# A hybrid pooling and neighbourhood-attention layer: ada_t blocks taken one by one, the first weight unit split in halves, modulation turns moved one channel tile ahead

## The chip, the cores and the metric

The kernel runs on 8 cores of one Trainium2 chip, four on each of two dies. Every core runs the same program on its own columns of the latent grid, with no traffic between cores. The metric is the device time in microseconds of the slowest core.

## The reference

One layer of a diffusion backbone, in fp32: x (1 x 1024 x 1024) latent tokens on a 16 x 64 grid, ctx (256 x 1024) context tokens, c and c_ctx conditioning vectors.

```
mod   = silu(c)     @ ada_w + ada_b   -> sh1, s1, g1, sh2, s2, g2        (6 x 1024)
mod_c = silu(c_ctx) @ ada_w + ada_b
h  = rmsnorm(x,   norm1_g) * (1 + s1)  + sh1
hc = rmsnorm(ctx, norm1_g) * (1 + cs1) + csh1
z = h @ w_in  -> u_pool, q, k, v, gate_pool, gate_na;   zc = hc @ w_in[k, v columns]
q, k: rmsnorm per head, axial rotary; 8 x 16 window attention + context keys, one softmax
pool: centred means over 2, 4, 8, 16 positions minus the token, per-group linear, scale
merged = sigmoid(gate_pool) * (pool @ w_branch_pool) + sigmoid(gate_na) * (na @ w_branch_na)
x1 = x + g1 * (merged @ w_out)
out = x1 + g2 * (relu(h2 @ w1)^2 @ w2),   h2 = rmsnorm(x1, norm2_g) * (1 + s2) + sh2
```

## The kernel before

A core owns 8 of the 64 grid columns (128 tokens) and holds 384 latent tokens (its own and the neighbours' for the windows) and the 256 context tokens, 640 in all, as five token tiles of 128 (T = 640, LAT = 384). Channels lie on partitions: xT has eight channel tiles of 128, k = 0 to 7 (KD = 8).

**Split products.** fp32 products are made of three fp32r ones (lines 494 to 496): each operand is its rounded part (hi) and the rest (lo), and hi x hi, lo x hi and hi x lo are summed in PSUM. Weights come in *units* of 128 x 1024 (512 KB). For each one ScalarE writes w_hi (line 856) and VectorE w_lo = raw - w_hi over the raw tile (line 1048). Both walk the units in their order by a function split_to(n), which works off all units up to n; TensorE waits in unit_ready for the semaphore lo_done. Units 0 to 3 are U_K, 4 to 7 U_Q, 8 to 11 U_V; for K, Q, V and P a unit holds two channel tiles of 512 output columns. U_K + i is used for channel tiles 2i and 2i + 1.

**Modulation vectors.** The shift and scale of the first norm come from sixteen ada_t blocks of 512 KB, two for each channel tile (shift and scale). The function ada1 (line 540) makes 16 fp32 products for a tile, which the profile shows as 32 instructions of line 551; turn_ada1 (line 556) turns the row that ScalarE has copied out (copy_row, line 867) into a column on all partitions (line 559); VectorE adds the bias and forms the gain (modulate, lines 1089 and 1093). The other four vectors come from 32 ada_r blocks, 512 KB each, which VectorE sums (sum_to, line 1068) and GpSimd loads through its own queue into a ring of four, each load waiting for the sum that frees its place; the first four wait until two channel tiles are rounded (h_done).

**The first stage, where the change lies.** TensorE: the sums of squares (line 571), ada1 for tile 0, the five diagonal products that spread 1/rms over all partitions (line 577, which wait for VectorE's diag, line 1112), turn 0, ada1 for tile 1, and then the K stage (narrow(U_K, ...), line 503): for each channel tile k five token tiles of three products, into five banks. `before(k)` stands ahead of a channel tile and `between(k)` ahead of its token tile 1. ScalarE: the first unit's w_hi, copy_row(0), the copy of 1/rms to rms_inv (line 879), then per tile k: a weight unit for k = 2, 4, 6, the modulation of xT in a latent and a context part (SPANS, line 886), copy_row(k + 1). VectorE: the first unit's w_lo, modulate(0), normalise (xT times rms_inv, line 1116), then per tile k: normalise(k + 1), a weight unit's w_lo for even k from 2 on, hi_h and lo_h (lines 1130 to 1137), modulate(k + 1), and some sums (R_SUMMED). Every engine works off its list in order, so an instruction that waits holds up all behind it. After the K stage come the Q stage (eight groups of three products), and the V stage, whose first unit's w_lo stands on VectorE behind the last Q units, three sums and the reductions of K's squares (line 1153).

**SP's queue** carries all other loads, in this order: c, eight xT tiles, the first part of the constants, t0, t1, U_K, t2 to t7, U_K + 1, t8 to t10, U_K + 2, t11 to t13, U_K + 3, t14, t15, then U_Q to U_V and the rest. t8 and later wait until the block eight before is used (ada_t_used); U_Q to U_Q + 3 lie in the places of t8 to t11 and wait for their use. All later units wait for w_used, the unit that had their place.

## Time and profile before

| what | value |
| --- | --- |
| median of three runs | 325.83 us (322.67 to 327.88) |
| the profiled execution | 326.56 us |
| its span, slowest core (core 2) | 324.6 us |
| spans of the eight cores | 318.4 to 324.6 us |
| busy: TensorE, VectorE, ScalarE, GpSimd | 90%, 78%, 57%, 13% |
| bytes moved, mean rate | 90.37 MB, 278 GB/s |
| mean granted clock of TensorE, core 2 | 0.879 of full speed |

All times inside an execution are counted from the first instruction of the core. The span is shorter than the execution's time by what lies around it. Busy shares are means over stages with different limits, so the sections below look at the first 100 us alone. A row's "idle before" is the time its engine stood still ahead of it, with what ended that. The granted clock is given in parts of 2.4 GHz.

### The profile page before, as it was taken

To read this page: it belongs to the slowest core of one execution; us is meant where nothing else is said; L and a number is where in the kernel's file an instruction comes from. 1 tells how busy PE (TensorE), PEld (TensorE's weight loads), DVE (VectorE), ACT (ScalarE), POOL (GpSimd) and SP (SyncE) were. 2 spreads that over 40 slices of the span, in tenths; PEclk is the share of its full clock that TensorE was granted. 3 is DMA by queue.
4 is the path that set the end of the run, shared out by engine and by line. 5 is a ranking of instruction groups with operands and counts; after the bars stand their busy time and mean duration, and the time that the engine had idled before them with its cause. 6 is when DMAs were issued, how large, how long until landed. Compare 5 with 4: busy or idle time off the path is not lost.

```text
span 324.6 us, 4230 instructions; the slowest of 8 cores (318.4 to 324.6 us)
## 1 busy us (share of the span) xinstructions
PE 290.6 (90%) x1544; PEld 235.7 (73%) x1544; DVE 254.6 (78%) x370; ACT 185.9 (57%) x254; POOL 42.6 (13%) x72
## 2 busy tenths in 40 slices
PE   0888968888999999999969998989999799996995
PEld 1776746676888899776747875878888688875783
DVE  0756586889998557989948988769999989867882
ACT  5524333465214663756727955755896688668930
POOL 2002011010111203988000000000110000000000
PEclk9959999998888888888886888856899999997999
DMA  6999999999984668998999981785999999999901
GB/s 162 298 348 335 337 322 308 330 339 327 343 288 145 211 239 249 287 327 290 306 302 349 281 264 69 181 339 161 330 304 331 354 338 334 315 317 356 355 2 65
DMA packets 25592, 90.37 MB, mean 278 GB/s; under 512 B 3042, under 2 KB 3170, under 8 KB 25572
## 3 DMA queue, kind: packets, MB, share of 16 engines
q1 hardware_dynamic: 20452, 71.76, 67.7%
q0 software_dynamic: 5120, 18.35, 17.3%
q8 instruction: 12, 0.20, 0.2%
q14 instruction: 8, 0.07, 0.1%
HBM read 89.58 MB, written 0.52 MB: 278 GB/s over the span
## 4 chain that ended last, share of the span: by engine, by line
PE 45%; DMA 20%; DVE 19%; POOL 7%; issue 5%; SPq 2%; ACT 1%; DVEq 0%; POOLq 0%; ACTq 0%
DMA raw<-in_units 14%; PE ps L494 11%; PE ps L495 11%; PE ps L496 11%; DVE w_lo L1048 10%; DVE acc L1068 4%; DMA raw<-in_ada_t 3%; DMA bias<-in_bias 3%; POOL win L439 2%; PE ps L551 2%; PE ps L649 1%; PE ps L650 1%; PE ps L648 1%; POOL up L432 1%; PE ps L784 1%
## 5 line engine op out<-in xcount | busy, mean ns | idle before, releaser
L1048 DVE TENSOR_TENSOR w_lo<-raw,w_hi 128x1024 fp32r<-128x1024 f32 x112 | 132.4, 1229 | 17.1 <-ACT w_hi L856 16.9
L856 ACT ACTIVATE w_hi<-raw 128x1024 fp32r<-128x1024 f32 x112 | 114.4, 1057 | 34.5 <-DMA raw<-in_units 23.7
L494 PE MATMUL ps<-w_hi,hi_h 128*128 128x512 f32 x88 | 37.6, 428 | 9.5 <-DVE lo_h L1137 6.6
L1068 DVE SCALAR_TENSOR_TENSOR acc<-ada_r,c_silu,acc 128x1024 f32<-128x1024 f32 x30 | 39.2, 1306 | 3.7 <-DMA ada_r<-in_ada_r 2.3
L456 POOL DMA_DIRECT2D ada_r<-in_ada_r x32 | 17.3, 540 | 183.7 <-DVE acc L1068 141.9
L495 PE MATMUL ps<-w_hi,lo_h 128*128 128x512 f32 x88 | 36.1, 411 | 0.0
L496 PE MATMUL ps<-w_lo,hi_h 128*128 128x512 f32 x88 | 36.1, 410 | 0.0
L494 PE MATMUL ps<-w_hi,aT_hi 128*128 128x512 f32 x64 | 26.3, 411 | 4.9 <-DVE aT_lo L1364 3.1
L494 PEld LDWEIGHTS ps<-w_hi,hi_h 128*128 128x128 f32 x88 | 17.8, 202 | 15.2 <-DVE lo_h L1137 5.6
L494 PE MATMUL ps<-w_hi,h_hi 128*128 128x512 f32 x64 | 27.2, 425 | 1.0 <-issue 1.0
L495 PE MATMUL ps<-w_hi,h_lo 128*128 128x512 f32 x64 | 26.8, 419 | 0.0
L496 PE MATMUL ps<-w_lo,h_hi 128*128 128x512 f32 x64 | 26.6, 416 | 0.0
L496 PE MATMUL ps<-w_lo,aT_hi 128*128 128x512 f32 x64 | 25.4, 397 | 0.0
L495 PE MATMUL ps<-w_hi,aT_lo 128*128 128x512 f32 x64 | 25.4, 397 | 0.0
L496 PEld LDWEIGHTS ps<-w_lo,hi_h 128*128 128x128 f32 x88 | 17.7, 202 | 3.7
L495 PEld LDWEIGHTS ps<-w_hi,lo_h 128*128 128x128 f32 x88 | 17.8, 202 | 3.0
L494 PEld LDWEIGHTS ps<-w_hi,aT_hi 128*128 128x128 f32 x64 | 12.4, 194 | 8.6 <-DVE aT_lo L1364 3.5
L494 PEld LDWEIGHTS ps<-w_hi,h_hi 128*128 128x128 f32 x64 | 13.2, 206 | 4.1 <-issue 1.4
L494 PE MATMUL ps<-w_hi,own_hi 128*128 128x512 f32 x32 | 15.3, 477 | 0.5 <-ACT gate L959 0.5
L496 PEld LDWEIGHTS ps<-w_lo,h_hi 128*128 128x128 f32 x64 | 13.2, 207 | 2.9
L886 ACT ACTIVATE xT<-xT,mod,gain 128x384 f32<-128x384 f32 (+1 forms) x16 | 9.6, 647 | 9.9 <-DVE gain L1093 9.2
L495 PEld LDWEIGHTS ps<-w_hi,h_lo 128*128 128x128 f32 x64 | 13.2, 207 | 2.7
(190 smaller groups left out, 499.6 us busy)
## 6 DMA issues: line engine op xcount, KB each, us to landing
raw<-in_units SPq DMA_DIRECT2D x112, 512.0 KB, 13.2
ada_r<-in_ada_r POOLq DMA_DIRECT2D x32, 512.0 KB, 9.8
raw<-in_ada_t SPq DMA_DIRECT2D x8, 512.0 KB, 12.4
ada_t<-in_ada_t SPq DMA_DIRECT2D x8, 512.0 KB, 16.2
xT<-in_xT SPq DMA_DIRECT2D x8, 320.0 KB, 7.9
bias<-in_bias POOLq DMA_DIRECT2D x8, 192.0 KB, 5.8
pack<-in_pack SPq DMA_DIRECT2D x1, 771.0 KB, 30.7
xn<-in_x SPq DMA_DIRECT2D x1, 512.0 KB, 5.3
```

Of the source, the lines that this page charges most:

```text
L432: own.done(TT(u[:, r, c], u[:, r, c], halo[:, n:n + 1].to_broadcast([P, c.stop - c.start]), ALU.mult))
L439: own.link(TT(win[b][:, :, i0:i1], src[:, :, i0 - step:i1 - step], src[:, :, i0 + step:i1 + step], ALU.add))
L456: pool.dma_start(ada_r[next_r % ADA_RING][:], a["ada_r"][next_r]).then_inc(d_r[next_r % ADA_RING], 16)
L494: mm(o, xh, wh, start=first, stop=False)
L495: mm(o, xl, wh, start=False, stop=False)
L496: return mm(o, xh, wl, start=False, stop=last)
L551: last = mm(bank[ADA_BANKS[k % 3]][group * C_PAD:(group + 1) * C_PAD, 0:P], c_silu[:, e, :], ada_t[(2 * k + m) % T_RING][:, e * P:(e + 1) ...
L648: mm(o, w_hi[t_hi][:, w], hi_h[:, k, x], start=(k == 0), stop=False)
L856: fn(w_hi[hi_slot(split)][:], raw[s][:], ACT.Copy).then_inc(hi_done, 1)
L886: fn(xT[:, k, x], xT[:, k, x], ACT.Identity, bias=mod1[:, k, c:c + 1], scale=gain1[:, k, c:c + 1]).then_inc(h_full, 1)
L1048: TT(w_lo[s][:], raw[s][:], w_hi[hi_slot(split)][:].bitcast(F32), ALU.subtract).then_inc(lo_done, 1)
L1068: ins = STT(out=acc[:, m, :], in0=src, scalar=c_silu[:, k, 0:1], in1=acc[:, m, :], op0=ALU.mult, op1=ALU.add)
```

## The change

Four edits, all in the first 60 us of the program.

1. The ada_t blocks of tile 0 are used one after the other (ada1_first): eight products for t0 once it has landed, then eight for t1. Before, both were waited for ahead of all sixteen. Each still counts up ada_t_used.
2. The first weight unit is rounded in halves. ScalarE no longer does it ahead of copy_row(0); it copies the latent part of rms_inv, then w_hi's first half (channel tile 0), then the context part of rms_inv; the second half comes behind the modulation of tile 0. VectorE makes w_lo's first half behind modulate(0) and its second behind normalise(1). TensorE waits for first_lo ahead of channel tile 0 and for the whole unit ahead of channel tile 1.
3. VectorE normalises the latent part of tile 0 as soon as its part of rms_inv is copied, ahead of modulate(0), and the context part behind w_lo's first half.
4. The order on TensorE in the K stage: turn 3 to turn 7 are run ahead of channel tiles 2 to 6 instead of behind the first token tile of these, and ada1 for tiles 4 to 7 behind the first token tile of channel tiles 2 to 5 instead of ahead of channel tiles 3 to 6. ada1(3) stands behind token tile 2 of channel tile 1; turns 1 and 2 stay where they were, and ada1(2) stays ahead of channel tile 1.

```diff
--- before.py
+++ after.py
@@ -300,6 +300,7 @@
     lo_done = sem("lo_done")
     w_used = sem("w_used")
     ada_t_used = sem("ada_t_used")
+    first_hi, first_lo = sem("first_hi"), sem("first_lo")
     ada_r_used = sem("ada_r_used")
 
     sig_done, silu_done = sem("sig_done"), sem("silu_done")
@@ -510,11 +511,13 @@
                     w = slice(e * HALF, (e + 1) * HALF)
                     if before:
                         before(k)
-                    if e == 0:
+                    if u == U_K and e == 0:
+                        pe.wait_ge(first_lo, 1)
+                    elif u == U_K or e == 0:
                         unit_ready(u)
                     for t, b in zip(tiles, banks):
-                        if between and t == 1:
-                            between(k)
+                        if between:
+                            between(k, t)
                         if h_wait and k == 0 and t == 0:
                             pe.wait_ge(h_lat_done, 1)
                         elif h_wait and t == (BLOCKS if k == 0 else 0):
@@ -553,6 +556,15 @@
                         if e == KD - 1:
                             last.then_inc(ada_t_used, 1)
 
+        def ada1_first(m):
+
+            pe.wait_ge(d_t[m], 16)
+            for e in range(KD):
+                group = 2 * m + e % 2
+                last = mm(bank[ADA_BANKS[0]][group * C_PAD:(group + 1) * C_PAD, 0:P], c_silu[:, e, :],
+                          ada_t[m][:, e * P:(e + 1) * P], start=(e < 2), stop=(e >= KD - 2))
+            last.then_inc(ada_t_used, 1)
+
         def turn_ada1(k):
 
             pe.wait_ge(row_copied, k + 1)
@@ -570,7 +582,8 @@
         for t in range(NT):
             last = mm(bank[SSQ_BANK][:, t:t + 1], xsum[:, t * P:(t + 1) * P], ones[:, 0:1], start=True, stop=True)
         last.then_inc(ssq_ps, 1)
-        ada1((0,))
+        ada1_first(0)
+        ada1_first(1)
 
         for t in range(NT):
             pe.wait_ge(diag_ready, t + 1)
@@ -579,19 +592,25 @@
         turn_ada1(0)
         ada1((1,))
 
-        def ada_before(k):
-
-            if 1 <= k < KD - 1:
-                ada1((k + 1,))
-
-        def turn_between(k):
-
-            if k < KD - 1:
+        def before_tile(k):
+
+            if k == 1:
+                ada1((2,))
+            elif 2 <= k < KD - 1:
                 turn_ada1(k + 1)
 
+        def between_tiles(k, t):
+
+            if k < 2 and t == 1:
+                turn_ada1(k + 1)
+            if k == 1 and t == 3:
+                ada1((3,))
+            elif 2 <= k < KD - 2 and t == 1:
+                ada1((k + 2,))
+
 
         pe.wait_ge(rb_copied, 1)
-        narrow(U_K, range(NT), range(NT), h_wait=True, before=ada_before, between=turn_between)
+        narrow(U_K, range(NT), range(NT), h_wait=True, before=before_tile, between=between_tiles)
         narrow(U_Q, (1,), (5,))
 
         def turn_k(pairs):
@@ -873,10 +892,12 @@
             fn(xsq[:, k % 2, :] if k else xsum[:, :], xT[:, k, :], ACT.Square).then_inc(sq_done, 1)
         act.wait_ge(ms_ready, 1)
         fn(rt[:, 0:NT], ms[:, 0:NT], ACT.Sqrt).then_inc(root_done, 1)
-        split_to(U_K + 1)
         copy_row(0)
         act.wait_ge(rb_ps, 1)
-        fn(rms_inv[:, :], flat[:, 0:T], ACT.Copy).then_inc(rb_copied, 1)
+        fn(rms_inv[:, 0:LAT], flat[:, 0:LAT], ACT.Copy).then_inc(rb_copied, 1)
+        act.wait_ge(d_w[slot(U_K)], 16)
+        fn(w_hi[hi_slot(U_K)][:, 0:HALF], raw[slot(U_K)][:, 0:HALF], ACT.Copy).then_inc(first_hi, 1)
+        fn(rms_inv[:, LAT:T], flat[:, LAT:T], ACT.Copy).then_inc(rb_copied, 1)
         for k in range(KD):
             if k >= 2:
                 split_to(U_K + k // 2 + 1)
@@ -885,6 +906,9 @@
                 act.wait_ge(xr_done, k + 2 if k else n + 1)
                 fn(xT[:, k, x], xT[:, k, x], ACT.Identity, bias=mod1[:, k, c:c + 1],
                    scale=gain1[:, k, c:c + 1]).then_inc(h_full, 1)
+            if k == 0:
+                fn(w_hi[hi_slot(U_K)][:, HALF:D], raw[slot(U_K)][:, HALF:D], ACT.Copy).then_inc(hi_done, 1)
+                split = U_K + 1
             if k < KD - 1:
                 copy_row(k + 1)
             if k == KD - 2:
@@ -1112,13 +1136,23 @@
             TS(diag[:, t, :], ident[:, :], rs[:, t:t + 1], None, ALU.mult).then_inc(diag_ready, 1)
 
         def normalise(k):
-            for x, c in (SPANS if k == 0 else ((slice(0, T), 0),)):
-                TT(xT[:, k, x], xT[:, k, x], rms_inv[:, x], ALU.mult).then_inc(xr_done, 1)
-
-        split_to(U_K + 1)
+            TT(xT[:, k, :], xT[:, k, :], rms_inv[:, :], ALU.mult).then_inc(xr_done, 1)
+
+        def normalise_first(n):
+            x, c = SPANS[n]
+            dve.wait_ge(rb_copied, n + 1)
+            TT(xT[:, 0, x], xT[:, 0, x], rms_inv[:, x], ALU.mult).then_inc(xr_done, 1)
+
+        def first_low(n):
+            x, s = slice(n * HALF, (n + 1) * HALF), slot(U_K)
+            dve.wait_ge((first_hi, hi_done)[n], 1)
+            TT(w_lo[s][:, x], raw[s][:, x], w_hi[hi_slot(U_K)][:, x].bitcast(F32), ALU.subtract)\
+                .then_inc((first_lo, lo_done)[n], 1)
+
+        normalise_first(0)
         modulate(0)
-        dve.wait_ge(rb_copied, 1)
-        normalise(0)
+        first_low(0)
+        normalise_first(1)
         for k in range(KD):
             if 1 <= k < KD - 1:
                 normalise(k + 1)
@@ -1137,6 +1171,8 @@
             TT(lo_h[:, k, x], xT[:, k, x], hi_h[:, k, x].bitcast(F32), ALU.subtract).then_inc(h_done, 1)
             if k == 0:
                 normalise(1)
+                first_low(1)
+                split = U_K + 1
             if k < KD - 1:
                 modulate(k + 1)
             if k >= KD - 2:
```

## Rows read from the trace of the kernel before

**Rows 1.** The page: busy us (share); TensorE and DMA by slice of 8.1 us.

```profile
PE 290.6 (90%) x1544; PEld 235.7 (73%) x1544; DVE 254.6 (78%) x370; ACT 185.9 (57%) x254; POOL 42.6 (13%) x72
...
PE   0888968888999999999969998989999799996995
...
DMA  6999999999984668998999981785999999999901
```

**Rows 2.** Chain of waits, first 100 us: start us, us, what.

```profile
7.45 10.95 DMA raw<-in_ada_t
...
18.53 1.94 PE ps L551 x32
20.47 2.45 PE ps L577 x10
...
41.24 24.52 DMA raw<-in_units
...
65.78 1.07 ACT w_hi L856
...
76.91 0.55 PE ps L494
```

**Rows 3.** Stretches (first, last of six): length, busy PE PEld DVE ACT POOL, PEclk, DMA, GB/s.

```profile
8.00:20.00 12.00, 9.62 (x74) 9.10 (x76) 7.87 (x18) 4.65 (x8) 0.00 (x0) 0.91 0.99 315
...
60.00:66.00 6.00, 3.90 (x20) 2.96 (x17) 4.67 (x8) 2.76 (x5) 0.53 (x1) 1.00 1.01 333
```

**Rows 4.** Core 2, TensorE: waits in 26 to 77 us, then its timeline.

```profile
PE ps L494 <- DVE lo_h L1137: 6.6, 5, 2.2
...
26.17 0.47 PE L494 MATMUL ps<-w_hi,hi_h 128*128 128x512 f32 x1 [1.30 <-DVE lo_h L1132]
...
42.99 0.50 PE L494 MATMUL ps<-w_hi,hi_h 128*128 128x512 f32 x1 [2.17 <-DVE lo_h L1137]
...
48.96 0.47 PE L494 MATMUL ps<-w_hi,hi_h 128*128 128x512 f32 x1 [1.03 <-DVE lo_h L1137]
...
55.07 0.50 PE L494 MATMUL ps<-w_hi,hi_h 128*128 128x512 f32 x1 [1.22 <-DVE lo_h L1137]
...
58.94 1.08 PE L551 MATMUL ps<-ada_t,c_silu 128*32 128x128 f32 x32
...
66.13 0.50 PE L494 MATMUL ps<-w_hi,hi_h 128*128 128x512 f32 x1 [1.22 <-DVE lo_h L1137]
```

**Rows 5.** Timeline of VectorE, core 2.

```profile
39.66 1.28 DVE L1068 SCALAR_TENSOR_TENSOR acc<-ada_r,c_silu,acc 128x1024 f32<-128x1024 f32 x1 [2.30 <-DMA ada_r<-in_ada_r]
...
62.12 0.16 DVE L1089 TENSOR_TENSOR mod<-ps,pack 128x4 f32<-128x4 f32 x1 [1.23 <-PE ps L559]
...
66.87 1.23 DVE L1048 TENSOR_TENSOR w_lo<-raw,w_hi 128x1024 fp32r<-128x1024 f32 x1 [0.80 <-ACT w_hi L856]
```

**Rows 6.** SP's issues; time to landing at 31.7 (t13) and 36.9 us (t15).

```profile
31.12 0.99 SPq L369 DMA_DIRECT2D ada_t<-in_ada_t  x2
...
35.99 1.04 SPq L369 DMA_DIRECT2D ada_t<-in_ada_t  x2
...
ada_t<-in_ada_t SPq DMA_DIRECT2D x1, 512.0 KB, 18.1
...
ada_t<-in_ada_t SPq DMA_DIRECT2D x1, 512.0 KB, 22.3
```

**Rows 7.** DMA queues from 55 to 58 us: packets, MB, share of 16 engines.

```profile
q1 hardware_dynamic: 192, 0.70, 72.6%
q0 software_dynamic: 67, 0.26, 25.6%
```

**Rows 8.** Core 1: TensorE timeline and stretch after it; core 2: 213 to 218 us.

```profile
66.98 0.79 PE L494 MATMUL ps<-w_hi,hi_h 128*128 128x512 f32 x1 [2.44 <-DVE lo_h L1137]
...
67.00:70.30 3.30, 3.30 (x8) 2.65 (x9) 3.30 (x3) 2.12 (x2) 0.53 (x1) 0.54 1.01 323
...
213.00:218.00 5.00, 3.99 (x15) 3.33 (x16) 3.33 (x12) 3.31 (x7) 0.00 (x0) 0.50 0.94 386
```

## The prediction

> **What bounds the kernel now.** The page comes first: TensorE is busy 90% of the span, and the line of DMA shares reads 9 or more from the second slice to the twelfth, about 8 to 97 us [rows 1]. The profiled execution took 326.56 us for a span of 324.6 us, 1.96 us around it; it lies 0.73 us above the 325.83 us median of the three runs, which spread from 322.67 to 327.88.
>
> The chain of waits tells which of the two it is while the change's stage runs [rows 2]. It goes over the second ada_t block, landing at 18.40, the block products of channel tile 0, the diagonal products, and the first K-stage products at 26.17; then it leaves TensorE for SP at 41.24, where a weight unit (U_Q + 1) is issued that lands 24.52 us later, at 65.76. From there it runs over ScalarE and VectorE to 76.91, the first product of the V stage, and TensorE's line on the page reads 9 in each of the ten slices from 81 to 162 us [rows 1]. So the V stage starts where it does because of a transfer. The table by stretches says why that transfer takes 24.52 us: from 8 to 66 us all six rows have a DMA share between 0.99 and 1.01 (first and last shown) [rows 3]. The engines are full; a transfer issued earlier only waits longer in its queue. The page's 78% of VectorE and the 90% of TensorE are bounds of other stages.
>
> TensorE's own list shows the gaps that the change can reach [rows 4]: five waits for lo_h, 6.6 us together, 2.17 of it ahead of channel tile 3, and the 1.30 us ahead of 26.17. VectorE's list shows what stands behind the largest [rows 5]: at 39.66 its first sum waited 2.30 us for a landing ada_r block, and the normalising, rounding and subtracting of tile 3 stand behind that sum in VectorE's order.
>
> **The change part by part.** I call the ada_t blocks t0 to t15 (two for each channel tile), "blocks of tile k" the 32 block products of L551 for it, "turn k" the product of L559, and "group k" the 15 products of the K stage for channel tile k.
>
> *Start.* Blocks of tile 0 are run t0 first, then t1. Now all 32 wait for t1 and take 1.94 us [rows 2]; afterwards up to half, 0.97 us, lies ahead of 18.40 if t0 has landed by then (nothing if not). The diagonal products follow the sooner by so much. The half-size copies (1.07 us whole [rows 2], so about 0.55 us a half) change places with other copies; on the way to the first product one half copy of w_hi and one half w_lo are left where whole ones were. The whole ones lay under the diagonal products; the halves lie partly open, which I price between 0 and 0.6 us and take at 0.1, since rms_inv's second part and the two parts of xT have to run there in any case. First product: 0.9 us earlier, near 25.3. No matmul, no transfer and no byte is added or taken away; one semaphore wait more on TensorE costs nothing that a row shows.
>
> *What that is worth.* Group 3 needs the rounded tile 3, which stands behind the sum at 39.66, which waits for an ada_r block. Its four first loads are issued once tile 1 is rounded, at 30.6 now, and nothing in the change moves that by more than some tenths. So group 3 starts at 43.0 again [rows 4], and the 0.9 us becomes a longer wait ahead of it: 3.1 us where 2.17 stood. Worth zero.
>
> *Turns one tile ahead.* From group 2 on, turn k + 1 is run before group k instead of after its first three products (0.8 us), and blocks of tile k + 2 stand after those three, a whole group earlier than now. VectorE then goes from tile k to k + 1 without waiting for TensorE: the 0.8 us and the semaphore's way fall out of each step, about 1.1 us for tiles 4 and 5. Groups 4 and 5 could start near 47.9 and 53.5 where they start at 48.96 and 55.07 [rows 4].
>
> *What is late next.* Blocks of a tile need their ada_t blocks. t13 is issued near 31.6 and lands 18.1 us later, at 49.7; t15 is issued near 36.5 and lands 22.3 us later, at 58.8 [rows 6]. Now the blocks of tile 7 run at 58.94 [rows 4], 0.1 us behind that landing: nobody sees the wait. In the changed order they stand inside group 5 after its first three products, near 54.4, and TensorE waits there 4.4 us with 12 products of group 5 queued behind. SP issues t14 and t15 some 2 us earlier, which in a full queue brings nothing. So: 58.8, blocks 1.08, the 12 products 3.0 (12 of the 15 between 55.07 and 58.94), turn 7, and VectorE has its result at 63.1 where it has it at 62.12 now [rows 5]. The step meant to be earlier is 1.0 us later.
>
> *The other queue.* GpSimd's ada_r loads are released by VectorE's sums. Four of them, released at 46 to 58 us now, move 1.4 to 3.6 us ahead as tiles 4 to 6 do. Between 55 and 58 us the software queue has 25.6% of the engines' time and the hardware queue 72.6% [rows 7]; in full stretches the two are near half and half. Filled up, that dip costs the weights 24% of 3 us, 0.75 us: t15 then lands near 59.5, and U_Q + 1 near 66.5. Bounds: 0, if no load moves, and 1.5 us, one whole block of 0.52 MB at the 333 GB/s of [rows 3]; the dip is the nearest row, so 0.75. Turn 7's result comes at 63.9, and tile 7 is ready 4.0 us after it as now (62.12 to 66.13), at 67.9. VectorE then takes w_lo of U_Q + 1, which it takes at 66.87 now [rows 5]; its chain from there to the V stage (three sums, reductions, four w_lo) is the same work in the same order, so the V stage starts 1.0 us later. By the Trainium skill (DMA: Bandwidth & Descriptors, Queues, rings and completion order) each DMA engine takes turns between the queues that have work, a packet each; by that rule every ada_r block sent ahead costs the weights its full time while both wait, and the sum would be the upper bound, 1.5.
>
> *The clock.* The two waits, 3.1 us ahead of group 3 and 4.4 to 5.1 us in group 5, are longer than any now in this stage. On core 1 a wait of 2.44 us ahead of 66.98 was followed by a granted clock of 0.54 from 67.0 to 70.3, the lower level of 1.2 GHz, while 2.17 us on core 2 was followed by none [rows 8]. What runs at half speed directly behind t15 delays turn 7: between 0 and 1.7 us (half of the 3.3 us of that row). The planned wait is nearer to the row that fell, but part of the low stretch can pass while TensorE still waits: I take 1.0. A fall at group 3 costs nothing, because group 5 waits for t15 anyway.
>
> **Sum.** 0 (start) + 0 (groups 4 and 5) + 1.0 (t15 and its place) + 1.0 (clock) = +2.0 us on 326.56, 328.6 us; set against the median, 0.73 lower, 327.8 us. It counts as no change: 2% is 6.5 us, about what a measurement of this kernel can tell.
>
> **The rivals.**
> 1. *The landings follow the issues.* If the queue is not what holds U_Q + 1, its landing moves with its issue, from 41.24 to about 36.5 (end of the blocks of tile 4), 4.7 us. Against it: six stretches of full DMA share [rows 3], and 24.52 us for what would take 1.6 alone. For it: only that VectorE and TensorE do have gaps. 326.56 - 4.7 = 321.9, or 321.1 on the median: within 2%. Chance 0.16.
> 2. *All gaps go.* The five waits and the 0.9 us of the start, 7.5 us, reach the V stage. That needs the ada_r landing at 39.6 and t15 to be earlier as well. 319.1, or 318.3: faster by over 2%, just. Chance 0.10.
> 3. *Slower by a long half-speed stretch.* The place is group 5. If the clock falls in the wait for t15 and stays low as in the stretch at 213 to 218 us, where it read 0.50 with TensorE busy 3.99 of 5.00 us [rows 8], all of the blocks of tile 7, the 12 products, group 6, group 7 and the Q stage run at half speed, over 10 us of products. That adds 3.9 us at turn 7 instead of 1.0, and 2 us or more at the Q stage's end, which then passes VectorE as what the V stage waits for. With the 1.0 it is +7 us: 333.6, or 332.8, slower by 2%. It decides from about 2 us of delay behind turn 7's slack on. Against it: on core 1 the stretch ended after 3.3 us. By the Trainium skill (TensorE: Matmul & The Clock Gate, Part 1) the low level is the default and activity lifts it; by this rule the low stretch would end by itself in group 5, which speaks for the 1.0. Chance 0.14.
>
> **Chances and range.** The forecast has 0.60. Faster by over 2% is most of rival 2: 0.08. Slower by over 2% is the upper half of rival 3: 0.08. The rest, 0.84, is within 2%. The forecast's own range runs from 0 to 1.7 us of clock and 0 to 1.5 us of queue around 327.8, with the spread of the runs before (2 to 3 us each way): 324.5 to 331. The range reaches down to rival 1 and ends at 321.0 and 331.5.
>
> **What the changed kernel's profile would show.** Right: first K product near 25.3; group 3 still near 43, with a wait of 3 us ahead; the longest TensorE wait of the stage, 4 to 5 us, ahead of L551 and ended by an in_ada_t transfer near 59; V stage's first product at 77.5 to 79.5; DMA share 1.0 from 8 to 66. Wrong: a landing of t15 well before 58 (then the engines were not full, or the software queue took less), group 7 before 65, or a V stage before 75. It would also be wrong if the later stages (waits for the bias transfers) move by more than the V stage does.

## The result, and the profile of the changed kernel

The changed kernel took 325.65 us (median of 20 executions, 324.62 to 327.40), the kernel before 328.92 us (20 executions, 322.67 to 333.42). The ratio of after to before is 1.005, 95% interval 1.0031 to 1.0069: about 1.6 us slower, and no change by the 2% that this measurement can tell. The medians stand the other way round because 13 of the 20 executions of before took 327.6 us or more, as executions do in which a die has a lower clock, and the ratio leaves such slow ones out. In a repetition on another chip the ratio was 1.0071 (1.0016 to 1.0127).

The profiled execution of after took 324.77 us, its span 322.7 us on core 4. From the page of after (busy us, share, instructions; then TensorE, granted clock and DMA share by slice of 8.07 us):

```profile
PE 281.7 (87%) x1544; PEld 224.8 (70%) x1544; DVE 253.5 (79%) x371; ACT 185.6 (58%) x256; POOL 44.8 (14%) x72
...
PE   1797997799999999997909998989969999987995
...
PEclk9957999599999999999967999859998999997999
...
DMA  7999999999989799997999971998999999999801
```

TensorE has the same 1,544 instructions in 281.7 us instead of 290.6 [rows 1], and yet the kernel is not faster. The saved 8.9 us are not the change's: they go with the granted clock (0.931 over core 4 here, 0.879 over core 2 before), to which the last part of this text returns. In the DMA line the start is as full as it was [rows 1].

The chain of waits of after, core 4, 30 to 82 us (start us, us, what):

```profile
37.05 21.37 DMA ada_t<-in_ada_t
...
58.55 1.93 PE ps L554 x32
...
65.29 0.17 DVE mod L1113
...
65.57 1.22 DVE w_lo L1072
...
69.16 1.22 DVE w_lo L1072
...
75.04 2.97 DVE ssq L1189 x5
...
78.01 1.14 DVE w_lo L1072
79.19 0.50 PE ps L495
```

Where the chain of before left TensorE for the transfer of a weight unit [rows 2], it now leaves for an ada_t block: t15, landing at 58.4. Behind it stand the block products of tile 7, turn 7, its result on VectorE at 65.29 (62.12 before [rows 5]) and VectorE's long list up to the V stage's first product at 79.19 (76.91 before [rows 2]). The timelines of after, core 4, show the wait itself, TensorE first and VectorE in the last two rows (start us, us, engine, line, operation, idle before it and what ended that):

```profile
26.67 0.77 PE L495 MATMUL ps<-w_hi,hi_h 128*128 128x512 f32 x1 [2.21 <-DVE lo_h L1166]
...
43.53 0.50 PE L495 MATMUL ps<-w_hi,hi_h 128*128 128x512 f32 x1 [0.28 <-DVE lo_h L1171]
...
58.55 1.93 PE L554 MATMUL ps<-ada_t,c_silu 128*32 128x128 f32 x32 [3.61 <-DMA ada_t<-in_ada_t]
...
60.41 0.80 PE L495 MATMUL ps<-w_hi,hi_h 128*128 128x512 f32 x1
...
40.20 1.28 DVE L1092 SCALAR_TENSOR_TENSOR acc<-ada_r,c_silu,acc 128x1024 f32<-128x1024 f32 x1 [1.47 <-DMA ada_r<-in_ada_r]
...
65.29 0.16 DVE L1113 TENSOR_TENSOR mod<-ps,pack 128x4 f32<-128x4 f32 x1 [6.48 <-PE ps L571]
```

TensorE stood 3.61 us and ran the blocks in 1.93 us, where the full clock takes 1.08 [rows 4]. The table by stretches of the same core (length, busy PE PEld DVE ACT POOL, granted clock, DMA share, GB/s) shows the granted clock there, 0.50 (the lower level of 1.2 GHz) from 58.5 to 64.1 us:

```profile
50.00:60.00 10.00, 5.92 (x61) 4.66 (x57) 8.09 (x12) 2.79 (x5) 1.58 (x3) 0.86 0.99 318
58.50:64.10 5.60, 5.55 (x41) 4.43 (x42) 0.32 (x1) 1.33 (x2) 0.00 (x0) 0.50 0.99 321
66.00:77.00 11.00, 10.48 (x47) 8.35 (x46) 10.97 (x13) 7.93 (x12) 1.59 (x3) 1.00 0.99 313
```

I use one number per core below, "**V ready**": the end of the w_lo that the V stage's first product waits for. Before, its median over the eight cores was 76.5 us (75.9 to 77.1); after, 79.0 (76.0 to 80.0). The eight cores of after are eight trials of the same program, and V ready follows the wait for t15: core 1 waited 0.5 us and was ready at 75.95, core 3 waited 1.8 and was ready at 76.66, and the six that waited 2.4 to 4.3 us were ready between 78.8 and 80.0. The order is not strict: core 0, the latest at 80.03, waited 2.64 us, and then ran all of tile 7's blocks and the 12 products at the lower clock.

### The profile page after: what moved, and what is told of

Its sections match the earlier page's. It is cut to its first block, busy times and chain, and to the rows that moved or that the text cites. A ratio compares the mean times of both kernels' runs of the same rounds, so it can differ in the third digit from the quotient of the medians.

```text
span 322.7 us, 4233 instructions; the slowest of 8 cores (311.0 to 322.7 us)
## 1 busy us (share of the span) xinstructions
PE 281.7 (87%) x1544; PEld 224.8 (70%) x1544; DVE 253.5 (79%) x371; ACT 185.6 (58%) x256; POOL 44.8 (14%) x72
## 4 chain that ended last, share of the span: by engine, by line
PE 37%; DMA 27%; DVE 20%; POOL 8%; issue 4%; ACT 2%; SPq 2%; ACTq 0%; DVEq 0%; POOLq 0%
DVE w_lo L1072 11%; DMA raw<-in_units 10%; PE ps L495 9%; PE ps L496 8%; PE ps L497 8%; DMA ada_t<-in_ada_t 7%; DMA bias<-in_bias 4%; DVE acc L1092 3%; DMA xT<-in_xT 3%; DMA ada_r<-in_ada_r 3%; POOL win L440 2%; POOL win L436 1%; PE ps L803 1%; PE ps L669 1%; PE ps L668 1%
## 5 line engine op out<-in xcount | busy, mean ns | idle before, releaser
L1072 DVE TENSOR_TENSOR w_lo<-raw,w_hi 128x1024 fp32r<-128x1024 f32 x111 | 131.0, 1227 | 9.3 <-ACT w_hi L875 9.2
L1092 DVE SCALAR_TENSOR_TENSOR acc<-ada_r,c_silu,acc 128x1024 f32<-128x1024 f32 x30 | 38.4, 1280 | 6.4 <-DMA ada_r<-in_ada_r 5.4
L495 PE MATMUL ps<-w_hi,h_hi 128*128 128x512 f32 x64 | 26.3, 411 | 1.0 <-issue 1.0
L497 PE MATMUL ps<-w_lo,aT_hi 128*128 128x512 f32 x64 | 26.3, 411 | 0.0
L496 PE MATMUL ps<-w_hi,aT_lo 128*128 128x512 f32 x64 | 26.3, 410 | 0.0
L496 PE MATMUL ps<-w_hi,h_lo 128*128 128x512 f32 x64 | 25.9, 404 | 0.0
L976 ACT ACTIVATE prob<-ps,nmax 128x640 f32<-128x640 f32 x8 | 6.4, 795 | 18.0 <-DVE nmax L1274 18.0
L495 PE MATMUL ps<-w_hi,own_hi 128*128 128x512 f32 x32 | 14.2, 443 | 2.5 <-DVE w_lo L1072 1.9
L497 PEld LDWEIGHTS ps<-w_lo,aT_hi 128*128 128x128 f32 x64 | 12.7, 199 | 2.9
## 6 DMA issues: line engine op xcount, KB each, us to landing
pack<-in_pack SPq DMA_DIRECT2D x1, 771.0 KB, 30.9
```

The costliest lines, as they stand in the source:

```text
L495: mm(o, xh, wh, start=first, stop=False)
L496: mm(o, xl, wh, start=False, stop=False)
L497: return mm(o, xh, wl, start=False, stop=last)
L976: fn(prob[:, n, :], flat[:, x0:x0 + T], ACT.Exp, bias=nmax[:, n:n + 1], accum_out=den[:, h:h + 1]).then_inc(exp_done, 1)
L1072: TT(w_lo[s][:], raw[s][:], w_hi[hi_slot(split)][:].bitcast(F32), ALU.subtract).then_inc(lo_done, 1)
L1092: ins = STT(out=acc[:, m, :], in0=src, scalar=c_silu[:, k, 0:1], in1=acc[:, m, :], op0=ALU.mult, op1=ALU.add)
```

## How the runs are read

Each execution lists span and mean granted clock of all eight cores, and the clock differs more from run to run than these kernels do. So beside the ratio I take all cores whose mean clock lies in the same band and compare the medians of their spans: in the band from 0.93 up, the 88 cores of before on the chip of experiments 1 to 4 (chip A) and the 114 on that of 5 to 7 (chip B) both have 316.6 us; experiment 8 and a repetition of 4 ran on a third, chip C. On chip B the changed kernel has 317.4 us in that band (74 cores), 0.8 more than before. In the first comparison, on another chip, it has 320.7 (159 cores). Of before only the profiled execution has its clocks on record there, at 0.88, so no band of that comparison can be set against another, and how much of the 3.3 us between the two chips is the chip's is not known. Of the executions of before on chip B seven had every core at 0.925 or more, with a median of 321.83 us; of the changed kernel three had, at 322.57, 323.53 and 325.22: 1.7 us more by their medians.

V ready comes from one profile for each kernel. The kernel before was profiled once, ahead of the experiments and not beside them, and the changed kernel's own two profiles are 2.1 us apart (79.0 and 76.9). A difference of a microsecond in V ready between two profiles is therefore not shown to be the kernels'; what the profiles do show is which wait stands where, and how the cores of one execution differ.

## The experiments

The diffs below are shortened to the lines that matter; where sums of ada_r move, the loads on GpSimd (load_r) move with them.

**1. The start alone, `e1_start`.** Edits 1 to 3 with the K stage's order of before:

```diff
 def before_tile(k):
-    if k == 1: ada1((2,))
-    elif 2 <= k < KD - 1: turn_ada1(k + 1)
+    if 1 <= k < KD - 1: ada1((k + 1,))
 def between_tiles(k, t):
-    if k < 2 and t == 1: turn_ada1(k + 1)
-    if k == 1 and t == 3: ada1((3,))
-    elif 2 <= k < KD - 2 and t == 1: ada1((k + 2,))
+    if k < KD - 1 and t == 1: turn_ada1(k + 1)
```

> The changed kernel with TensorE's old order in the K stage: only the ada_t blocks taken one by one, the first unit in halves and the split normalising are left of the change. Theory (the V stage starts when the full DMA engines deliver, and the order edit is what costs): no transfer wait ahead of the ada_t block products in the K stage, group 3 near 43 to 44.5 us, V stage's first product near 77, ratio to before 0.998 to 1.002. Rival 1 (landings follow issues): the 0.9 us of the start reach the V stage, 76, ratio 0.997. Rival 2 (the start edits are what made the changed kernel 0.5% slower): ratio 1.004 or more, V stage near 79.

Measured: V ready 76.6 (before 76.5). No core waited for t15. The first K products lay between 25.0 and 26.6, with a median of 25.7 (before 25.5 to 26.7, median 26.2), and group 3 at 42.4 to 44.4: on core 0 of this run it waited 2.66 us at 42.68. Ratio 1.013 (0.995 to 1.030), too wide to say anything; the spans by clock band are 316.2 against 316.6, 323.1 against 322.4, 328.3 against 327.4. The start edits are worth nothing, in either direction, that these runs can tell.

**2. The order alone, `e2_order`.** The kernel before with edit 4 only:

```diff
-    ada_before: 1 <= k < KD - 1: ada1((k + 1,));  turn_between at t == 1: turn_ada1(k + 1)
+    before_tile: k == 1: ada1((2,));  2 <= k < KD - 1: turn_ada1(k + 1)
+    between_tiles: k < 2, t == 1: turn_ada1(k + 1);  k == 1, t == 3: ada1((3,));  2 <= k < KD - 2, t == 1: ada1((k + 2,))
```

> The kernel before with the new order of turns and ada_t block products alone; the start is the old one. Theory: the same wait for an ada_t transfer inside group 5 as in the changed kernel, 3 to 5 us, V stage's first product near 79, ratio 1.003 to 1.007. Rival 2 (the start edits cost): no such loss, ratio 1.000, V stage near 77. On the clock: if the waits in this stage are what keeps TensorE from the 0.81 level later, this kernel's clocks are 0.93 or more as in the changed kernel, and those of the start-only kernel can fall to 0.88.

Measured: V ready from 74.6 to 79.8, median 76.2. The wait is there on seven of the eight cores, but its length is not the same, 0.3 to 4.3 us: t15 landed between 56 and 60 us. Totals of waits, cores 4 and 5 (the line waits for what: us in total, times, longest), between 50 and 80 us, and in the attention stage:

```profile
PE ps L551 <- DMA ada_t<-in_ada_t: 1.1, 1, 1.1
...
PE ps L690 <- DVE naT L1255: 3.4, 1, 3.4
...
PE ps L551 <- DMA ada_t<-in_ada_t: 6.1, 2, 4.3
...
PE ps L690 <- DVE naT L1255: 8.8, 1, 8.8
```

Core 4 waited 1.1 us for t15, was ready at 74.7 and had a span of 306.6 us; core 5 waited 4.3 us, was ready at 79.8 and had 319.6 us. The five cores that waited 1.1 us or less were ready at 75.4 on the median, the three that waited 3 us or more at 76.4, 77.7 and 79.8. So the order by itself gains about a microsecond where the wait is short and loses up to 3 us where it is long. The expected 79 on all cores missed that, and with 76.2 against the 76.6 of experiment 1 on the same chip the order cost nothing there on the median. Ratio 0.996 (0.985 to 1.007); by clock band 318.4 against 316.6, 323.4 against 322.4, 329.9 against 327.4: 1 to 2.5 us longer in each. The two readings do not quite agree: the ratio can't tell a loss from a gain, and the bands (106 cores) lean to a loss.

**3. All but the last turn, `e3_late7`.** The changed kernel with the blocks and the turn of tile 7 back in their old place, so that no product of group 5 is queued behind t15 (groups 6 and 7 still are):

```diff
-    elif 2 <= k < KD - 1: turn_ada1(k + 1)
+    elif 2 <= k < KD - 2: turn_ada1(k + 1)
+    elif k == KD - 2: ada1((KD - 1,))          # turn 7 behind the first token tile of 6
-    elif 2 <= k < KD - 2 and t == 1: ada1((k + 2,))
+    elif 2 <= k < KD - 3 and t == 1: ada1((k + 2,))
```

> The changed kernel, but the block products of channel tile 7 stand ahead of group 6 and turn 7 behind group 6's first token tile, as before the change; tiles 3 to 6 stay one ahead. Theory (what costs is that TensorE waits for t15 with 12 products of group 5 queued behind): the wait for t15 is shorter, 1 to 3 us, and covers no product; V stage's first product between 77 and 78, ratio 1.000 to 1.003, so 1 to 1.5 us ahead of the changed kernel. Rival 3 (the ada_r loads sent ahead delay the weights, whatever TensorE's order for tile 7): V stage stays near 79, ratio 1.005.

Measured: V ready 76.4 on the median (77 to 78 expected), 75.6 to 77.2; waits for t15 of 0 to 2.45 us, with no product of group 5 behind. The changed kernel itself was not run on this chip, and the order alone had 76.2 here, so what this edit gains at the V stage stays open. Ratio 1.015 (1.005 to 1.025), but by clock band 316.9 against 316.6, 322.2 against 322.4, 327.6 against 327.4: no difference. The ratio takes its runs from the mixed clocks of this chip, and its place above 1 is not explained by anything in the trace.

**4. t15 sooner, `e4_t15_first` and `e4_again`.** The changed kernel with t14 and t15 ahead of U_K + 3 in SP's queue:

```diff
-        load_unit(U_K + 3)
         load_t(2)
+        load_unit(U_K + 3)
```

> The changed kernel with SP issuing t14 and t15 ahead of weight unit U_K + 3, which is used first in group 6. Theory (full engines work a queue off in order, so a transfer lands one block time, 1.5 us or with the other queue's share up to 3 us, earlier when one is taken from ahead of it): t15 lands near 56.5 where it landed at 58.4 to 59.9, and the V stage starts 1.5 to 2.5 us earlier than in the changed kernel, near 77, ratio 0.999 to 1.002. Rival 4 (not t15 but U_Q + 1's landing holds the V stage): t15 earlier, V stage still near 79.

> The changed kernel with only t14 and t15 ahead of U_K + 3, a second time, since the first set gave no interval for it. V stage's first unit ready at 75 to 76 (median of eight cores), 1 us ahead of the kernel before and 1 to 2 us ahead of the changed kernel. Theory: that much arrives at the end, ratio 0.995 to 1.000. Rival (U_K + 3 is late now): wait for w_lo ahead of group 6, V stage at 77 or later, ratio 1.004 or above.

Measured: t15 landed at 53.3 to 56.3 (median 54.7), the waits for it were 0 to 2.8 us, V ready was 75.5 (74.9 to 77.2), a microsecond ahead of the kernel before. U_K + 3, now behind it in the queue, landed at 57.6 on the median where it had 51.9 before. On chip C V ready was 76.2, later than the 75 to 76 expected, U_K + 3 landed at 58.3, and the ratio was 1.0072 (1.0015 to 1.0128), above the expected 1.000 and where the rival put it. By clock band 315.2 against 316.6, 321.3 against 322.4, 327.0 against 327.4 on chip A; 322.8 against 322.8 and 327.6 against 328.0 on chip C. Sending t15 sooner shortens the wait for it and makes another load late; the gain over the kernel before is 0.4 to 1.4 us in the bands of chip A, 0 and 0.4 in those of chip C.

**5. The changed kernel once more, `after_again`,** on chip B.

> The changed kernel itself, on the chip of the runs that it is compared with here. The start-only kernel had its V stage's first unit ready at 76.6 us (median of eight cores) on the earlier chip, the order-only kernel at 76.2, the changed kernel in its first profile, on another chip, at 79.0. Theory (t15's landing inside group 5): 78 to 79 again on cores where TensorE waits 2 us or more for t15, 76 where it lands early; what differs from the order-only kernel is how late t15 lands, not the program. Rival (the two edits add up to something that neither does alone): 79 on every core whatever t15 does. On the clock: if the 0.81 level is the chip's doing and not the program's, it appears here as it did in the other kernels; if the waits of the changed order keep it away, all cores read 0.93 or more as in the 20 runs of the first comparison.

Measured: V ready 76.9 (75.0 to 78.6), half a microsecond behind the kernel before where the first comparison had 2.5. Core 2 waited 3.24 us for t15 and was ready at 78.61, core 4 waited 0.51 and was ready at 74.96. The pattern is the same with smaller waits (0.5 to 3.2 us; t15 landed at 57.9 on the median, 59.2 in the first comparison). Ratio as told above.

**6. Without the other queue, `e5_r_behind_k` and `e6_r_half`.** Both have the edit of 4 and move loads and sums of ada_r out of the K stage, all of them or half:

```diff
-R_SUMMED = (0, 0, 1, 2, 4, 5, 6, 7)
+R_SUMMED = (0, 0, 0, 0, 0, 0, 0, 0)        # half: (0, 0, 0, 0, 1, 2, 3, 4)
-        pool.wait_ge(h_done, 2)
+        pool.wait_ge(h_done, 8)            # half: 3
-        sum_to(8)    sum_to(10)    sum_to(10 + t)    sum_to(14)
+        sum_to(0)    sum_to(2)     sum_to(2 + t)     sum_to(8)     # half: 4, 6, 6 + t, 12
```

> The changed kernel with t14 and t15 ahead of U_K + 3, and with all ada_r loads and sums taken out of the K and Q stages: the first loads wait until all eight channel tiles are rounded, the sums stand later (4 by the end of V, 8 and 16 in the P stage instead of 12, 14 and 16). Theory (the DMA engines are full up to the V stage and the ada_r queue takes up to half of them): group 3 no longer waits for a sum and starts near 39.5, t15 lands near 45, no wait for it, and the V stage's first unit is ready between 69 and 72 instead of 75.5 to 79. The sums pushed into the P stage cost VectorE 5 us at a time when it has 8 us of slack between 100 and 120, so most of 4 to 6 us should arrive: ratio 0.980 to 0.995. Rival (landings follow issues, the software queue does not matter): V stage at 74 or later. Rival (VectorE's sums are the bound later): V stage early, P or gate stage with waits of 5 us or more for w_lo, ratio 1.00 or above.

> As the kernel before it in this list, but half way: the first ada_r loads wait for three rounded channel tiles instead of two, the sums by the end of the K stage are 4 instead of 8, then 8 by the end of V, 12 and 16 in the P stage. Theory: group 3 no longer waits for a sum (near 39.5), t15 lands 3 us earlier than with all sums in place, V stage's first unit ready between 72 and 74; ratio 0.985 to 0.998. Rival as above: V stage at 75 or later.

With no ada_r block landing ahead of 66 us, t15 lands at 44.8 to 46.0, the waits of the K stage are gone and V ready is 68.3 (66.5 to 71.5), 8 us ahead of the kernel before. With half it is 71.0. The edit takes two things away at once, the loads from the queues and the sums from VectorE (eight and four of them, 1.28 us each); these runs don't separate what each is worth. And the times are 338.05 us, ratio 1.045 (1.036 to 1.054) where 0.980 to 0.995 was expected and the rival had said 1.00 or above, and a ratio of 1.014 (1.007 to 1.022); in the band from 0.93 up 322.5 and 321.2 us against 316.6. Core 3 with all of them moved, by stretches:

```profile
26.00:66.00 40.00, 39.65 (x333) 31.12 (x334) 26.41 (x48) 18.74 (x32) 2.26 (x4) 0.96 0.99 322
120.00:140.00 20.00, 4.74 (x12) 3.65 (x12) 11.05 (x10) 0.00 (x0) 6.97 (x9) 0.51 0.83 294
```

Its waits between 66 and 185 us:

```profile
PE ps L495 <- DVE w_lo L1072: 23.6, 2, 22.2
DVE acc L1092 <- DMA ada_r<-in_ada_r: 17.9, 8, 8.2
```

TensorE worked 39.65 of 40 us in the K stage, and 4.74 of 20 from 120 on: VectorE's sums now waited for their blocks in a later stage, and the w_lo that TensorE needs stood behind them. The same two lines of core 3 with half of them moved, 66 to 170 us:

```profile
DVE acc L1092 <- DMA ada_r<-in_ada_r: 12.1, 5, 5.9
PE ps L495 <- DVE w_lo L1072: 10.7, 2, 9.6
```

**7. Both mends, `e7_both`.** Experiments 3 and 4 in one kernel.

```diff
 # e4_t15_first, and in the K stage the lines of e3_late7
+            elif k == KD - 2:
+                ada1((KD - 1,))
```

> The two mendings of the first set together: block products and turn of channel tile 7 at their old places, and t14, t15 issued ahead of U_K + 3. Theory: t15 lands near 57 and no product waits behind it, so nothing of the changed kernel's loss is left; the V stage's first unit is ready at 75.0 to 76.0, no earlier than with the new issue order alone, because from there U_Q + 1's landing holds it. Ratio 0.996 to 1.001. Rival (TensorE's order for tile 7 still counts): 74.5 or earlier.

Measured: V ready 77.5 (75.3 to 79.2), not the 75 to 76 expected. With the blocks of tile 7 late and t15 early the wait did not go, it changed its name. On core 4 it was 4.45 us for lo_h ahead of group 6. That lo_h stands on VectorE behind the w_lo of U_K + 3, which landed at 59.7 there, since t14 and t15 had gone ahead of it (TensorE, VectorE, ScalarE):

```profile
63.42 0.77 PE L495 MATMUL ps<-w_hi,hi_h 128*128 128x512 f32 x1 [4.45 <-DVE lo_h L1173]
...
60.78 1.23 DVE L1074 TENSOR_TENSOR w_lo<-raw,w_hi 128x1024 fp32r<-128x1024 f32 x1 [4.02 <-ACT w_hi L877]
...
59.69 1.06 ACT L877 ACTIVATE w_hi<-raw 128x1024 fp32r<-128x1024 f32 x1 [7.99 <-DMA raw<-in_units]
```

This is the rival that the repetition of experiment 4 names. U_K + 3 landed at 56.6 to 59.7 us over the eight cores, 51.9 on the median before, and seven of them waited 0.7 us or more ahead of group 6.

Its spans in the full-clock band are 317.1 against 316.6.

**8. The ada_r work spread out, `e8_spread4` and `e9_spread2`.** As in 6, four or two sums later, the shift carried on through all later stages so that no stage gets them in a heap:

```diff
-R_SUMMED = (0, 0, 1, 2, 4, 5, 6, 7)
+R_SUMMED = (0, 0, 0, 0, 1, 2, 3, 4)        # two later: (0, 0, 0, 1, 2, 4, 5, 6), and so on below
-        pool.wait_ge(h_done, 2)
+        pool.wait_ge(h_done, 3)
-        sum_to(8)   sum_to(10)   sum_to(14)   sum_to(16)   sum_to(R_BEFORE_HEADS)
+        sum_to(4)   sum_to(6)    sum_to(10)   sum_to(12)   sum_to(14)
-        sum_to(R_BEFORE_HEADS + 2 * p + 1)
+        sum_to((16, 17, 19, 21, 22, 24)[2 * p])
```

> The changed kernel with t14 and t15 ahead of U_K + 3 and four of the ada_r sums moved out of the K stage, this time into the attention stage and not into the P stage: 4 sums by the end of the K stage, 8 or 9 by the end of V, 10 and 12 in the P stage, 14 ahead of the heads, 24 by the last heads as before. The half-way kernel lost its 5 us again in the P stage, where VectorE waited 10 to 12 us for ada_r blocks and TensorE 8 to 10 us for w_lo. Theory: V stage's first unit ready at 70.5 to 72 as there, no wait of VectorE for ada_r blocks above 2 us and none of TensorE for w_lo above 2 us between 100 and 130, ratio 0.985 to 0.997. Rival (the engines' bytes up to the attention stage are what counts, wherever they stand): the stage from 110 to 170 gives the 5 us back, ratio 1.00 or above.

> The same with two sums moved instead of four: 6 by the end of the K stage, 12 and 14 in the P stage, 16 ahead of the heads, 24 by the last heads. Theory: V stage's first unit ready at 72.5 to 74, ratio 0.990 to 0.998. Rival as above: ratio 1.00 or above.

Four later: V ready 71.6, ratio 1.016 (1.006 to 1.026). Two later: V ready 74.8, later than the 72.5 to 74 expected. In the band of 0.86 to 0.905, where both kernels have 27 cores or more, the spans are 326.9 and 328.1 us against 322.8. Waits of core 3 with four later, 70 to 175 us:

```profile
DVE acc L1092 <- DMA ada_r<-in_ada_r: 10.1, 2, 8.8
PE ps L495 <- DVE w_lo L1072: 9.1, 1, 9.1
```

The debt came due between 138 and 163 us on all cores, where experiment 6 had it between 104 and 139. With two later a new wait stood inside the K stage as well, on core 3 before group 4: VectorE's sum waited for the later first block, and the rounding of tile 4 behind it.

```profile
50.68 0.77 PE L495 MATMUL ps<-w_hi,hi_h 128*128 128x512 f32 x1 [4.12 <-DVE lo_h L1171]
...
46.11 1.29 DVE L1092 SCALAR_TENSOR_TENSOR acc<-ada_r,c_silu,acc 128x1024 f32<-128x1024 f32 x1 [4.06 <-DMA ada_r<-in_ada_r]
```

No kernel tried here beats the one before by more than its measurement can tell. The wait for t15 guards data, so it was never taken away by itself; it was reached only through the order and through earlier loads.

## Why the forecast held, and where its steps missed

**Start.** The step said first product 0.9 us earlier, near 25.3. It missed in the changed kernel: 24.7 to 26.8, with a median of 26.1 where before had 26.2. The step had counted VectorE's and ScalarE's halves but not the blocks of tile 1, which stand between the diagonal products and group 0. TensorE's timeline of after, core 0:

```profile
23.95 1.72 PE L554 MATMUL ps<-raw,c_silu 128*32 128x128 f32 x32 [2.65 <-DMA raw<-in_ada_t]
```

Six of the eight cores waited there for t3 for 0.2 us or more, up to 2.65 us (before, two did, up to 0.79), and on core 0 the blocks then took 1.72 us instead of 1.08. The gain of the diagonal products turned into a wait for the next landing. The price of the step for the end, nothing, agrees with experiment 1, as far as its few runs can tell.

**Group 3.** Forecast 43 with 3.1 us ahead of it. Measured 43.0 to 44.8, with 2.4 to 3.0 us on seven cores and 0.28 on core 4, where TensorE was still busy with group 2 until 43.25. VectorE's sum waited 1.47 us for an ada_r block at 40.20, as it did at 39.66 [rows 5]. The mechanism held. The place is 1.1 us late: over the eight cores group 3 began at 43.0 on the median before and at 44.1 after, since the first ada_r block landed at 39.6 before and at 40.8 after, though it was issued at 30.9 and 31.1. The working had allowed that landing some tenths. Its 2.17 us of wait before was also that of one core; the other seven had 0.2 to 1.1.

**Groups 4 and 5.** Forecast near 47.9 and 53.5, a microsecond and more earlier than before. Group 5 began at 53.98 on core 4. On the other seven cores it began at 54.6 to 56.5, and the medians of the eight are 50.0 and 55.5 for the two groups where before has 49.0 and 55.2. So this step missed on all cores but one. On six of the seven TensorE ran at the lower clock behind its wait ahead of group 3, as on core 5 (columns as in the table by stretches):

```profile
45.50:48.80 3.30, 3.30 (x33) 2.55 (x26) 3.27 (x5) 0.47 (x2) 0.53 (x1) 0.50 0.92 338
```

The prediction had said that a fall of the clock at group 3 costs nothing because group 5 waits for t15 anyway. TensorE did wait for t15 on all eight cores, so what is lost here stands inside that wait.

**t15 inside group 5.** This is the step that carries the forecast. Landing 59.5 forecast, 57.8 to 59.8 measured over the eight cores (58.4 on the slowest); wait 4.4 to 5.1 forecast, 0.5 to 4.3 measured, 3.61 on the slowest. The place, the releaser and the twelve products behind it were as written. The size was put at one end of a spread. Issue plus time to landing gives t15 of before at 56.6 to 58.7 us over the eight cores (median 58.1), and the 58.8 of the working was the latest of them, read on one core out of eight. The wait came out shorter than forecast also because group 5 started later.

**The other queue.** Forecast: the dip in the software queue fills. On core 4 it did. From 55 to 58 us its DMA queues in after (packets, MB, share of 16 engines), against 72.6% and 25.6% on core 2 before [rows 7]:

```profile
q1 hardware_dynamic: 134, 0.49, 50.8%
q0 software_dynamic: 124, 0.48, 45.0%
```

The Trainium skill (DMA: Bandwidth & Descriptors, Queues, rings and completion order) has each engine take turns between queues that have work; 134 packets against 124 agree with that. On most other cores the dip stayed. The software queue had 16 to 26% of the engines' time on five of them, 34.5% on core 6 and 39.6% on core 2; the median of the eight is 26% after and 27% before. So this step held on one core, in part on two, and missed on the rest.

The price of 0.75 us on t15 came out near the number all the same: the median landing over eight cores went from 58.1 to 59.2 us, although SP issued it 2.1 us earlier on the median. That the order of the K stage does this is not shown, for experiments 1 and 2, on one chip, have 56.9 and 57.0. That ada_r loads hold t15 back is shown by experiment 6: without them it landed at 45.2 on the median, and at 55.7 in experiment 7, on the same chip with the same order of SP's queue and all ada_r loads in place.

**The clock.** Priced at 1.0 us with 1.7 as its bound. On core 4 the low stretch ran from 58.5 to about 64 us: 0.85 us on the block products, and some eight products 0.43 us apart instead of 0.23, 1.6 us more. Together 2.4 us, above the bound. On core 2 the blocks took 1.08 us, and the low stretch came behind them:

```profile
60.50:63.90 3.40, 3.40 (x8) 2.64 (x9) 0.00 (x0) 1.33 (x2) 0.00 (x0) 0.50 1.02 319
```

From the start of tile 7's blocks to the start of group 6 it is 4.0 us on cores 1 and 3, which had waited 0.5 and 1.8 us and kept the full clock. On the six others, with waits of 2.4 to 4.3 us, it is 5.4 to 6.7. So the term was zero on two cores and 1.4 to 2.7 us on six, 1.4 as the mean of eight: the 1.0 was too small and the bound of 1.7 too narrow, because it halved one stretch's length instead of counting the products that would stand in it. Rival 3, the long stretch at 7 us, did not come: the stretch at half clock ended by 64.1 us on core 4, where a product took 0.40 us again, and by 65.2 on every core.

**Sum.** +2.0 us at the V stage forecast, +2.3 (V ready on core 4 against core 2, 79.14 and 76.85) and +2.5 on the medians measured; on chip B +0.4. A small misreading stands in the way there without effect: between the w_lo at 66.87 and the V stage VectorE has two sums before, not three. End to end the forecast was a ratio of 1.006 (327.8 over 325.83), and 1.005 and 1.007 were measured. Part of that closeness is luck. The wait for t15 came out shorter than in the working and the clock term larger, and the two errors partly cancel; one step was missing altogether; and the two kernels' clocks were not alike.

**What the forecast did not have: the delay grows.** The sum carried the V stage's delay to the end one for one. Over the 38 cores at a mean clock of 0.93 or more in the profiled executions of after, of its repetition and of experiments 1 to 4 and 7, the span follows V ready with 2.2 us for each microsecond (correlation 0.88): eight cores ready before 75.5 have a median span of 311.2 us, ten ready from 78 on have 321.0. Where the rest appears is the attention stage. The chain of waits of after, first a piece of core 1 (ready at 75.95, span 311.0), then one of core 0 (ready at 80.03, span 321.1):

```profile
137.62 8.79 DMA bias<-in_bias
...
151.69 14.36 DMA bias<-in_bias
```

TensorE's timeline of the same two cores:

```profile
163.51 0.74 PE L703 MATMUL ps<-pack,prob 128*128 128x128 f32 x5 [1.90 <-DVE naT L1285]
...
169.13 1.30 PE L703 MATMUL ps<-pack,prob 128*128 128x128 f32 x5 [7.91 <-DVE naT L1285]
```

On core 0 a bias transfer took 14.36 us, VectorE's part of the softmax waited for it, and TensorE stood 7.91 us; on core 1 8.79 us and 1.90 us. That is 6 us of the 10 between the spans. TensorE's wait for naT was 1.9 to 8.3 us over the eight cores of after and at most 4.0 before, but before ran these stages at a clock of 0.81, so the two can't be set against each other. That late cores meet a fuller queue there fits, but it is a correlation: a core whose transfers are slow in the first stage may simply be slow in the second as well. Experiments 6 and 8, ready 2 to 8 us early and not faster, show that V ready alone does not set the end.

**The rivals.** That landings follow issues fell. It was told of U_Q + 1: on the median of eight cores that unit was issued at 42.7 us before and at 38.9 after, and landed at 64.5 and at 65.7, later and not 4 us earlier. t15, issued at 37.05 on core 4, took 21.37 us; what did move it was taking loads out from ahead of it (experiments 4 and 6). That all gaps go fell with the 3.61 us. I had said that a move of the later stages beyond the V stage's own would make the text wrong; between the slowest core of after and its core 1 the later stages did move by more than the V stage, so that sentence has not stood up, as far as cores of one execution can tell.

## What to carry to other kernels

Before moving an instruction ahead in an in-order engine, look up when its own transfer lands, on every core, and count what is queued behind it: here one turn moved a group ahead turned a hidden landing near 58 us into a 0.5 to 4.3 us stall with twelve products behind. In this kernel, whose DMA engines are full in that stage, sending one load sooner swapped one wait for another, and taking loads out of the full stretch moved them to the next one, where an in-order engine passed the wait on (5 to 8 us won at the V stage with four to eight sums moved, 9 to 24 us of TensorE's stalls for w_lo later on core 3). Read a wait or a landing on all cores: three steps of this forecast (the landing ahead of group 3, the start of groups 4 and 5, the filled dip) were read on one core and missed on most. With clocks that differ between executions, sort cores by granted clock before comparing kernels.

## What the runs showed of the chip

**A third granted level.** In the profile of before every core read 0.81 over long stretches (core 2 from 75 to 171 us without a break, cores 4 to 7 from 31 or 32 us on), and in the profile of after none did; that goes with the 8.9 us of TensorE time at the head of this text. It is no property of the change, since the repetition of the changed kernel had cores at 0.875 to 0.90 and others at 0.95 in one execution. The spans that go with it differ by more than anything tried here gained: on chip A the cores of before have a median span of 316.6 us with a mean clock of 0.93 or more, 322.4 between 0.86 and 0.905, and 327.4 between 0.81 and 0.85. That all 20 executions of after in the first comparison had full clocks, and before there often not, is left open.

**It goes by pairs of cores.** Cores 4 and 6 of experiment 4, one die, same program, both busy throughout the same 20 us:

```profile
77.00:97.00 20.00, 20.00 (x89) 16.53 (x89) 19.09 (x45) 5.29 (x9) 2.11 (x4) 1.00 0.98 336
...
77.00:97.00 20.00, 20.00 (x78) 16.61 (x77) 19.29 (x44) 4.59 (x8) 2.11 (x4) 0.81 0.98 331
```

Over the 177 executions that list clocks, cores 2n and 2n + 1 were never more than 0.036 apart in mean clock (708 pairs), while the two pairs of a die were over 0.03 apart in 156 of 354 cases. The Trainium skill (TensorE: Matmul & The Clock Gate, Part 1) tells of a peak-current limit of 13/16, which is 0.8125 and agrees with the value here; it has a whole die fall to it under dense products, where these rows show one pair of a die at it and the other not.

**What stays open.** Why t15 lands anywhere from 56 to 60 us on cores that run one program, or a bias transfer takes 14 us on a late core; and how much of the ratios of experiments 1, 3 and 8, with 6 to 13 executions each at mixed clocks, belongs to the kernels. Nor is it known what the order of the K stage costs on average: it was 2.5 us at the V stage in one pair of profiles and 0.4 in another.
